# A mixer's beginning: conditioning scales loaded first, the context ahead of the shifts, turns and identity products between the loads

## What was changed

The loads of group 0 are cut anew: four loads for the scale's columns (each 256 rows x 1024), then the first chunk of `w_in` and the context, then four loads for the shift's columns. The products go to two banks with even and odd row tiles on different partitions; the turn is now a matmul by `PAIR_SUM` (the sum of the identity's two halves), which adds the two. The scaling goes from PSUM to SBUF as soon as the scale is there, for both sides; the shift is added by ScalarE (as a bias, while it makes the high part) and by VectorE (in the same instruction as the subtraction for the low part). The context is transposed between the shift's products. The first two uses are now both of chunk 0 (tokens, then context). Identity products stand between the products. The wait on `M.ada.mc` ahead of chunk 2's load is new. Waits that count these semaphores elsewhere are raised to match.

```diff
@@ -1511,6 +1511,8 @@
...
     AB, MTB = M.PS[:, 0, :], M.PS[:, 1, :]
+    AB_SHIFT = M.PS[:, 4, :]
+    SCALE_LOADS, SHIFT_LOADS = range(1, 5), range(5, 9)
...
         dst = M.R[:, SR * slot:SR * slot + SR]
         if m == 0:
             sp.dma_start(dst[0:1], b_ada[:, SR * g:SR * g + SR]).then_inc(s.r_in[slot], 16)
+        elif g == 0:
+            j, col = (n - 1, D) if n in SCALE_LOADS else (n - 5, 0)
+            sp.dma_start(dst.rearrange("p (a n) -> p a n", a=2),
+                         w_ada[256 * j:256 * j + 256, col:col + D].rearrange("(a p) n -> p a n", p=128)).then_inc(s.r_in[slot], 16)
         else:
             sp.dma_start(dst, w_ada[128 * (m - 1):128 * m, SR * g:SR * g + SR]).then_inc(s.r_in[slot], 16)
 
     def product(n):
-        g, m = divmod(n, 9)
-        slot, u = n % R_SLOTS, n // R_SLOTS
+        slot, u = place(n)
+        rows = M.R[:, SR * slot:SR * slot + SR]
         if n == 0:
             e.wait_ge(s.cs, 1)
             e.wait_ge(M.ones_set, 4)
         e.wait_ge(s.r_in[slot], 16 * u + 16)
-        if m == 0:
-            at_least(e, s.mr, 4 * g)
-        for q in range(4):
-            rhs = M.R[:, SR * slot + 512 * q:SR * slot + 512 * q + 512]
-            lhsT = M.ONES[0:1, 0:32] if m == 0 else M.CS[:, m - 1, :]
-            mm = e.matmul(AB[32 * q:32 * q + 32, :], lhsT, rhs[0:1] if m == 0 else rhs, start=m == 0, stop=m == 8)
+        if n == 0:
+            for bank, col in ((AB, D), (AB_SHIFT, 0)):
+                for q in range(2):
+                    mm = e.matmul(bank[32 * q:32 * q + 32, :], M.ONES[0:1, 0:32], rows[0:1, col + 512 * q:col + 512 * q + 512],
+                                  start=True, stop=False)
+        else:
+            j, bank = (n - 1, AB) if n in SCALE_LOADS else (n - 5, AB_SHIFT)
+            for kk in range(2):
+                for q in range(2):
+                    at = 64 * kk + 32 * q
+                    mm = e.matmul(bank[at:at + 32, :], M.CS[:, 2 * j + kk, :], rows[:, D * kk + 512 * q:D * kk + 512 * q + 512],
+                                  start=j == 0 and kk == 1, stop=j == 3)
         mm.then_inc(s.r_used[slot], 1)
...
@@ -1573,27 +1585,50 @@
...
+    def first_rows_out(shift):
+        slot, u = place(8 if shift else 4)
+        a.wait_ge(s.r_used[slot], u + 1)
+        if shift:
+            a.wait_ge(s.mt, 1)
+        else:
+            a.wait_ge(M.ones_set, 3)
+        a.activation(M.MR[:, 0, :], AB_SHIFT if shift else AB, ACT.Copy).then_inc(s.mr, 2)
+
+    def pair_sum():
+        v.wait_ge(M.small_in, M.n_small)
+        v.wait_ge(M.ones_set, 4)
+        v.tensor_tensor(M.PAIR_SUM, M.ID[:, 0:64], M.ID[:, 64:128], ALU.add).then_inc(s.mc, 1)
+
+    def first_turn(shift):
+        e.wait_ge(s.mr, 4 if shift else 2)
+        e.wait_ge(s.mc, 2 if shift else 1)
+        for b in range(4):
+            mm = e.matmul(MTB[:, 64 * b:64 * b + 64], M.MR[:, 0, 128 * b:128 * b + 128], M.PAIR_SUM, start=True, stop=True)
+        mm.then_inc(s.mt, 1)
+
+    def first_columns_out(shift):
+        v.wait_ge(s.mt, 2 if shift else 1)
+        v.tensor_copy(M.MC[:, 0 if shift else 16:16 if shift else 32].rearrange("p (q b w) -> p q b w", q=2, b=4),
+                      MTB[:, 0:256].rearrange("p (b q r) -> p q b r", b=4, q=2)[:, :, :, 0:2]).then_inc(s.mc, 1)
...
@@ -1602,7 +1637,9 @@
...
+    (load, product, weighted_rows, bias_row, partition_sums, rows_out, turn_rows, columns_out,
+     first_rows_out, pair_sum, first_turn, first_columns_out) = conditioning(nc, M, A["w_ada"], A["b_ada"])
+    SCALED = [x.rearrange("p t (k n) -> p (t k) n", n=T) for x in (M.mix_XN, M.CX)]
...
@@ -1613,7 +1650,7 @@
...
     def uses():
-        order = [(0, 0), (1, 0), (0, 1), (1, 1)]
+        order = [(0, 0), (0, 1), (1, 0), (1, 1)]
         order += [(c, side) for c in range(2, len(CHUNKS)) for side in range(2 if CHUNKS[c][1] == "v" else 1)]
...
@@ -1640,10 +1677,12 @@
...
-        for n in range(9):
+        for n in range(5):
             load(n)
         sp.dma_start(CH_PART(M.RAW, 0), w_in_v[:, :, CHUNKS[0][0]:CHUNKS[0][0] + 256]).then_inc(s.w_first[0], 16)
         sp.dma_start(M.CX, A["ctx"].rearrange("(t p) n -> p t n", p=128)).then_inc(s.cx_in, 16)
+        for n in range(5, 9):
+            load(n)
         sp.dma_start(CH_PART(M.RAW, 1), w_in_v[:, :, CHUNKS[1][0]:CHUNKS[1][0] + 256]).then_inc(s.w_first[1], 16)
         for n in (*range(10, 18), 9):
...
@@ -1682,6 +1721,7 @@
...
         inverse_rms(1, s.rs_c)
+        p.wait_ge(M.ada.mc, 3)
         for c in range(2, len(CHUNKS)):
...
@@ -1718,16 +1758,18 @@
...
             square(n)
-        rows_out(0)
+        first_rows_out(shift=False)
         high(0)
+        for n in range(2, 4):
+            square(n)
+        first_rows_out(shift=True)
+        a.wait_ge(M.ada.mc, 3)
         for side in range(2):
             for k in range(KT):
                 a.wait_ge(s.tm, KT * side + k + 1)
-                a.activation(SIDES[side][0](k), M.TM[k % 4], ACT.Copy).then_inc(s.xh, 1)
-                if side == 0 and k in (3, 5):
-                    square(2 + k // 5)
-            if side == 0:
-                high(1)
+                a.activation(SIDES[side][0](k), SCALED[side][:, k], ACT.Identity,
+                             bias=M.MC[:, 2 * k + side:2 * k + side + 1]).then_inc(s.xh, 1)
+        high(1)
...
@@ -1810,30 +1852,33 @@
...
+        pair_sum()
         rope_dve()
         scaled(0)
-        columns_out(0)
-        v.wait_ge(M.ada.mc, 1)
+        first_columns_out(shift=False)
+        v.wait_ge(M.ada.mc, 2)
         mc = M.MC[:].rearrange("p (f w) -> p f w", w=2)
         for who in range(2):
             n.add(v.scalar_tensor_tensor(M.MSC[:, who], mc[:, 8:16, who], 1.0, M.GC[:, GC_N1:GC_N1 + 8], ALU.add, ALU.mult))
         n.wait()
-        low(0)
+        for side in range(2):
+            v.wait_ge(s.turned, 4 * side + 4)
+            for k in range(KT):
+                v.tensor_scalar(SCALED[side][:, k], TRB[k // 2][:, T * (k % 2):T * (k % 2) + T],
+                                M.MSC[:, side, k:k + 1], None, ALU.mult).then_inc(s.tm, 1)
+            if side == 0:
+                low(0)
+                scaled(1)
+        first_columns_out(shift=True)
+        v.wait_ge(M.ada.mc, 3)
         for side in range(2):
             for k in range(KT):
-                m = KT * side + k
-                v.wait_ge(s.turned, m // 2 + 1)
-                at_least(v, s.xl, m - 3)
-                v.tensor_scalar(M.TM[k % 4], TRB[m // 2 % 4][:, T * (k % 2):T * (k % 2) + T],
-                                M.MSC[:, side, k:k + 1], mc[:, k, side:side + 1], ALU.mult, ALU.add).then_inc(s.tm, 1)
-                if k % 2:
-                    for kk in (k - 1, k):
-                        v.wait_ge(s.xh, KT * side + kk + 1)
-                        v.tensor_tensor(SIDES[side][1](kk), M.TM[kk % 4], SIDES[side][0](kk).bitcast(f32),
-                                        ALU.subtract).then_inc(s.xl, 1)
-            if side == 0:
-                scaled(1)
-                low(1)
+                v.wait_ge(s.xh, KT * side + k + 1)
+                v.scalar_tensor_tensor(SIDES[side][1](k), SCALED[side][:, k], mc[:, k, side:side + 1],
+                                       SIDES[side][0](k).bitcast(f32), ALU.add, ALU.subtract).then_inc(s.xl, 1)
+        low(1)
+        v.wait_ge(s.xl, 2 * KT)
...
@@ -1934,15 +1979,28 @@
...
-        for n in range(9):
+        e.wait_ge(M.small_in, M.n_small)
+        for n in range(4):
+            product(n)
+            if n:
+                keep_warm(e, M, 5, 7)
+        e.wait_ge(s.ch, 2)
+        for m in range(4):
+            transposes(m)
+        product(4)
+        keep_warm(e, M, 5, 6)
+        first_turn(shift=False)
+        keep_warm(e, M, 5, 38)
+        for n in range(5, 9):
+            product(n)
             if n == 6:
-                e.wait_ge(M.small_in, M.n_small)
-                e.wait_ge(s.ch, 2)
-                for m in range(4):
+                e.wait_ge(s.ch, 6)
+                for m in range(4, KT):
                     transposes(m)
-            product(n)
-        turn_rows(0)
-        keep_warm(e, M, 5, 18)
+            else:
+                keep_warm(e, M, 5, 6 if n == 8 else 12)
+        first_turn(shift=True)
+        keep_warm(e, M, 5, 9)
...
@@ -1951,7 +2009,7 @@
...
             for k in range(KT):
-                if m == 0 and n in (0, 2):
+                if m == 0 and n in (0, 1):
                     e.wait_ge(s.xl, KT * side + k + 1)
                 for q, (w, x) in enumerate([(hi, xh), (hi, xl), (lo, xh)]):
...
@@ -2051,10 +2109,6 @@
...
         for n in range(N_FIRST):
-            if n == 1:
-                e.wait_ge(s.ch, 6)
-                for m in range(4, KT):
-                    transposes(m)
...
```

More of the change, by code:

```diff
@@ L1574, in partition_sums @@
         mm.then_inc(s.cs, 1)
-    def rows_out(g):
[L1577 to L1581, removed]
+    def first_rows_out(shift):
[20 more added lines that the diff above has]
```

(19 more changed lines are left out.)

## The computation

```python
mod_x = silu(c) @ w_ada + b_ada            # the conditioning of the tokens
mod_c = silu(c_ctx) @ w_ada + b_ada        # and of the context
sh1, sc1, g1, sh2, sc2, g2 = split(mod_x, 6)
csh1, csc1, ...            = split(mod_c, 6)
ux = (rms_norm(x, norm1) * (1 + sc1) + sh1) @ w_in
uc = (rms_norm(xc, norm1) * (1 + csc1) + csh1) @ w_in     # keys and values only are used of it
...
x = x + g1 * mix_out(...)
hx2 = rms_norm(x, norm2) * (1 + sc2) + sh2
x = x + g2 * hier_moe(hx2, ...)            # 32 experts, two of one group per token
```

## The kernel as it stood

| | before |
|---|---|
| median of the runs | 1827.16 us |
| the profiled execution's own time, and its span | 1829.77 us, 1828.0 us |
| granted TensorE clock, mean over the span | 0.995 of full speed |
| TensorE busy | 1782.4 us (98%) |
| VectorE, ScalarE busy | 1029.4 us (56%), 800.2 us (44%) |
| DMA, mean over the span | 242 GB/s, 442.04 MB |
| first projection (matmul of line 1961) starts | 37.26 us |
| TensorE idle in all stretches of 20 us from 120 to 200 us | 0 |
| DMA share of its time, 300 to 640 us (the experts) | 1.01, at 420 to 421 GB/s |

### One profiled run, no edit

The page is one execution under the profiler, slowest core; times in us unless marked ns, Lnnn a source line. Parts: engine busy times, 40 slices in busy tenths (PEclk is TensorE's granted clock), DMA queues, the critical chain, the costliest instruction groups (busy, mean ns, idle before and its releaser), DMA issues.

```text
span 1828.0 us, 28022 instructions
## 1 busy us (share of the span) xinstructions
PE 1782.4 (98%) x10268; PEld 1353.0 (74%) x10268; DVE 1029.4 (56%) x1562; ACT 800.2 (44%) x1346; POOL 113.4 (6%) x132
## 2 busy tenths in 40 slices
PE   6999999999999989999999999999999999999999
PEld 3976544444444458888999998888888888878887
DVE  4872322121221247666878876666676665757665
ACT  2253222122121245545655554554555554755453
POOL 1020000000000010000122211000000001300000
PEclk8999999999999999999999999999999999999999
DMA  9877689999999977767555554566657665037663
GB/s 376 328 267 300 261 363 421 420 421 421 422 422 420 421 255 212 201 177 198 162 157 155 138 157 132 145 195 186 190 157 204 187 192 227 2 93 200 180 198 111
DMA packets 318402, 442.04 MB, mean 242 GB/s; under 512 B 12149, under 2 KB 271221, under 8 KB 290421
## 3 DMA queue, kind: packets, MB, share of 16 engines
q1 hardware_dynamic: 315464, 431.59, 69.3%
q0 software_dynamic: 2592, 8.41, 1.3%
q10 hardware_dynamic: 272, 1.05, 0.2%
HBM read 439.95 MB, written 1.05 MB: 241 GB/s over the span
## 4 chain that ended last, share of the span: by engine, by line
PE 47%; DVE 3%; POOL 1%; issue 0%; ACT 0%; DVEq 0%; POOLq 0%; ACTq 0%
PE PS L452 13%; PE PS L469 10%; PE PS L563 10%; PE PS L454 7%; PE PS L941 1%; PE PS L677 1%; PE PS L740 1%; PE PS L1391 1%; PE PS L726 1%; POOL RSH L1140 1%; PE PS L254 1%; PE PS L1368 1%; PE PS L644 1%; DVE SSH L1133 0%; DVE XHL L144 0%
## 5 line engine op out<-in xcount | busy, mean ns | idle before, releaser
L452 PE MATMUL PS<-XHL,HI 128*128 128x512 f32 x1344 | 478.6, 398 | 1.3 <-DVE LO L301 1.3
L454 PE MATMUL PS<-XHL,LO 128*128 128x256 f32 x1344 | 377.2, 281 | 0.0
L452 PEld LDWEIGHTS PS<-XHL,HI 128*128 128x128 f32 x1344 | 252.5, 188 | 63.2 <-DVE LO L301 1.7
L301 DVE TENSOR_TENSOR LO<-RAW,HI 128x2048 fp32r<-128x2048 f32 x88 | 201.7, 2292 | 128.9 <-ACT HI L297 128.1
L454 PEld LDWEIGHTS PS<-XHL,LO 128*128 128x128 f32 x1344 | 253.8, 189 | 3.1
L563 PE MATMUL PS<-HI,XHL 128*128 128x384 f32 x752 | 203.8, 341 | 0.8 <-DVE LO L545 0.8
L297 ACT ACTIVATE HI<-RAW 128x2048 fp32r<-128x2048 f32 x84 | 159.8, 1903 | 5.5 <-DMA RAW<-ffn_w_in 3.6
L469 PE MATMUL PS<-HI,HH 128*128 128x512 f32 x352 | 138.7, 394 | 0.7 <-DVE HL L394 0.7
L563 PEld LDWEIGHTS PS<-HI,XHL 128*128 128x128 f32 x752 | 136.6, 188 | 3.1 <-issue 1.2
L469 PE MATMUL PS<-LO,HH 128*128 128x512 f32 x352 | 138.0, 392 | 0.0
L469 PE MATMUL PS<-HI,HL 128*128 128x512 f32 x352 | 137.1, 389 | 0.0
(11 more groups left out here) (414 smaller groups left out, 3134.7 us busy)
## 6 DMA issues: line engine op xcount, KB each, us to landing
RAW<-ffn_w_in SPq DMA_DIRECT2D x176, 512.0 KB, 5.7
RAW<-ffn_w_out SPq DMA_DIRECT2D x88, 512.0 KB, 3.7
RAW<-a_w_in SPq DMA_DIRECT2D x69, 512.0 KB, 5.4
R<-w_ada SPq DMA_DIRECT2D x24, 1024.0 KB, 12.1
R<-w_up SPq DMA_DIRECT2D x22, 1024.0 KB, 18.7
R<-w_down SPq DMA_DIRECT2D x20, 1024.0 KB, 20.2
SPLIT<-w_gate SPq DMA_DIRECT2D x19, 1024.0 KB, 19.6
R<-w_gate SPq DMA_DIRECT2D x18, 1024.0 KB, 17.1
```

The source lines that it names most:

```text
L301: v.tensor_tensor(M.LO[:, j, 0:2048], M.RAW[:, j, 0:2048], M.HI[:, j, 0:2048].bitcast(f32), ALU.subtract).then_inc(s.gu_lo[j], 1)
L452: e.matmul(GU[j][:, q].rearrange("p (a n) -> p a n", a=2), gu(M.HI, j)[:, q, k, :], M.XHL[:, :, k, :], start=k == 0, stop=False)
L454: m = e.matmul(GU[j][:, q, T:], gu(M.LO, j)[:, q, k, :], XH[:, k, :], start=False, stop=k == KT - 1)
```

## Forecast, written ahead of the run

The prediction took the mixer's start to be bound by the load-to-projection chain, then by TensorE behind VectorE at half clock. Terms -0.9, +5.9 and +0.3 gave 5.3 us off: 1821.9 us, between 1818.5 and 1826.

## On the chip

Run time stayed within half a per cent, up by 0.33%.

The kernel became slower: 1835.64 us against 1829.17 us in the same comparison (medians of 5 runs each), a ratio of 1.0033 with a 95% interval of 1.0023 to 1.0044. The profiled execution after took 1835.34 us, its span is 1833.5 us against 1828.0 us.

The account below looks back on a forecast made before the run.

Parts of the forecast that it names:

- The first projection starts 0.9 us later, at 38.1 us: Mixer's start: shift loads land at 33.5 us, VectorE's context scaling and shift columns end at 37; counted as -0.9 us.
- four uses 5.9 us quicker: Mixer's first four uses: warm TensorE, context's turns within the loading time and a faster pace win 5.9 us, ending near 62.2.
- The later loading doesn't eat the gain: Mixer's later loading: earlier conditioning sums free slots and fill idle DMA; 0.3 us won of a 1.33 us wait.
- The experts' stage moves as a whole: Experts after the mixer: loads are released by the mixer's end, so their stage, at 421 GB/s, shifts without changing length.
- The strongest way to the other side: Loading stage at half clock: first projection near 40 us at the old pace, gain swallowed, 1829 us; no separate chance given.

## Review

### Why the prediction was wrong

The forecast was 1821.9 us, 5.3 us faster than before; the measured median is 1835.64 us, 0.33% slower than the kernel before (1829.17 us in the same comparison).

**The step that failed** is that the new identity products were taken to keep TensorE warm at no cost. The sum had no term for them. But they stand in TensorE's queue like any other product, and the products behind them start only when they are done: the block of 38 ran from 26.79 to 35.42 us and the first product of a shift load started right behind it, though it could have run from 27.7 us on (there it waited for its data once all identity products were out); with 57 in the block it started at 39.18 us. The price could be read from the kernel before, in this row of TensorE:

```profile
30.89 4.18 PE L78 MATMUL PS<-ID 128*128 128x128 f32 x36
```

These are its 18 calls, two records each, 0.23 us a call. There they cost nothing, as TensorE still waited 2.18 us behind them before the first projection at 37.26 us. The change has 104 calls, some 24 us at that rate. Those from 21.67 us on alone, 83 calls, are some 19 us, and TensorE had no such room: with all of them left out it waited 8.8 us in all between 20 and 60 us.

**Main cause of the measured outcome**: identity products on TensorE's own path delay the shift's products, and with them the first projection, to 51.3 us, where it started at 37.3 us before and starts at 41.0 us with the same change but no identity products: 10.3 of the 14.1 us of delay are theirs. The other 3.7 us stay open: without identity products the shift's first product waited 5.2 us for its load, which now comes behind two megabytes more, and the context's turns ran at half clock; the two weren't taken apart. With the 38 alone taken out the kernel took 1830.1 us, with all taken out 1826.7 us, faster than before (ratio 0.9981, 0.9972 to 0.9991), and with 57 in place of 38 1839.7 us. The loading order isn't the main cause: with the shift loads moved ahead again and the identity products kept the kernel took 1836.2 us.

Point by point:

- *The first projection starts 0.9 us later, at 38.1 us.* It started at 51.3 us. The rest of the estimate, with data and chains alone, was off by 2.9 us: without identity products it was 41.0 us. VectorE's scaling of the context, whose end was put at 37 us, ended at 39.0 us, as the context's turns before it ran at half clock (3.6 us instead of 2.0); the shift's columns and the first pieces took the rest.
- *TensorE at full clock, the first use (48 matmuls of a chunk of `w_in` with the tokens) in 6.8 us instead of 10, the second directly behind, four uses 5.9 us quicker.* Right: the first use took 5.8 us, the second followed with no wait, and from the first projection to ScalarE's copy of the fourth use it was 23.3 us instead of 30.0, 6.7 us won. But the identity products aren't needed for this: without any it was 23.5 us, and the granted clock was 1.00 between 40 and 45 us, where it was 0.50 before.
- *The later loading doesn't eat the gain, 0.3 us won, as VectorE starts its conditioning sums some 7 us earlier and the idle DMA at 50 to 70 us is filled.* Right in direction, too small: 1.6 us from the copy of the fourth use to that of the tenth, alike in all five kernels with the new order; the wait of 1.33 us for a chunk's low part is gone. The way there was missed: the sums began at 60.3 us instead of 55.3 (9.0 us behind the first projection instead of 18.0), and the DMA share between 50 and 60 us was 0.45 instead of 0.67. Only without identity products did they begin earlier, at 50.3 us, with a share of 0.93.
- *The experts' stage moves as a whole.* Right: 5.8 us later at the copy of the tenth use, 5.8 us at the first expert load, 5.5 us in the span.
- *The strongest way to the other side*, half clock through the loading, was the wrong danger. The granted clock was 1.00 from 20 us on; the price of keeping it there was the loss. With all identity products out the half clock did come, between 30 and 35 us, and that kernel was 8.9 us faster by the medians than the one that kept the clock up.

The Trainium skill, in TensorE: Matmul & The Clock Gate, What's actually happening, says that the throttled state is the default and activity releases it. The traces agree as far as they go: the granted clock was 0.50 between 30 and 35 us without identity products, where TensorE had waited 5.2 us, and 1.00 with them, where it never waited. The same page, Wait — 56ns, not 53.3ns?, gives 55.6 ns from start to start for 128 columns at 2.4 GHz (its run is of bf16 matmuls); here a call of the float32 identity product with 128 columns takes 0.229 us at full clock, some four times that, and the measurement decides what such filler costs.

### What to carry to other kernels

Filler on an engine that works in order is free only where the engine would wait for longer than the filler lasts. Price it from a row of the profile (calls times the time of one, at the clock that it will have) and compare it with the wait; when it is too long, it turns a wait for data into a wait for nothing, and the profile then shows an engine that is busy and never idle, which looks like health. The sign is a stretch in which no row of the busy engine has an idle time before it while the engines that it feeds wait (here VectorE, 8.1 us for the turns of the context). And a full clock is a means: without filler the half clock cost 1.7 us at the turns and 0.9 us at a product ahead of them, and yet the first projection came 10.3 us earlier than with it.

### What the hardware showed that was not expected

- The bias row's product took 1.93 us for 8 records before and 3.62 us after (first row before, second after), for the same 8 records of 1x32 by 512, both at the beginning. Before, the four products wrote to four different groups of 32 partitions; now they write to two groups in each of two banks. TensorE's weight loads after show two pauses of 0.65 us in it. That the groups of partitions are the reason wasn't tried; without identity products a later product waits for its data again, so it costs nothing at the end here.

```profile
7.43 1.93 PE L1543 MATMUL PS<-R,ARENA 1*32 1x512 f32 x8 [7.43 <-DMA R<-b_ada]
...
7.55 3.62 PE L1547 MATMUL PS<-R,ARENA 1*32 1x512 f32 x8 [7.55 <-DMA R<-b_ada]
```

- The granted clock came back to full with no identity product at all: it was 0.50 between 30 and 35 us, 0.94 between 35 and 40, and 1.00 between 40 and 60 us. TensorE had run turns and conditioning products from 32.13 to 37.6 us without a wait. The kernel before, with its 18 identity calls and a wait of 2.18 us behind them, had 0.50 between 40 and 45 us.
